# Causal attention in a 2-layer block: query tiles from the last to the first within each pair of heads

### Which function is being tuned?

```python
def _causal_softmax_attention(q, k, v, scale, log_forget_cum=None):
    key_pos = jnp.arange(k.shape[2])
    def block(i, qb, *fq):
        q_pos = i * BLOCK_Q + jnp.arange(BLOCK_Q)            # BLOCK_Q = 128
        logits = jnp.einsum('bhqd,bhkd->bhqk', qb, k).astype(jnp.float32) * scale
        if log_forget_cum is not None:
            logits = logits + fq[0][..., :, None] - log_forget_cum[:, :, None, :]
        mask = key_pos[None, :] <= q_pos[:, None]
        probs = jax.nn.softmax(jnp.where(mask, logits, -jnp.inf), axis=-1)
        return jnp.einsum('bhqk,bhkd->bhqd', probs.astype(v.dtype), v)
```

### Which lines change?

The list of units is reversed. The tiles within a unit, every instruction's shape, the number of instructions, the buffers and the pipeline stay; the first unit of each pair now holds 8 blocks (tile 7) and the last one 7 blocks (tiles 3 and 2). The blocks of the units in order become 8, 7, 8, 6, 7.

```diff
-CAUSAL_UNITS = (((3, 4), (2, 3)), ((4, 5), (0, 1)), ((5, 6), (1, 2)), ((6, 7),), ((7, 8),))
+CAUSAL_UNITS = (((7, 8),), ((6, 7),), ((5, 6), (1, 2)), ((4, 5), (0, 1)), ((3, 4), (2, 3)))
```

### Where does the old version spend its time?

One profiled execution on the slowest core, in us unless ns is written; L12 is line 12 of the kernel. 1 busy time (PEld: TensorE's weight loads), 2 busy tenths in 40 slices (PEclk: granted clock), 3 DMA queues, 4 the chain that ended last, 5 costly groups with the idle time before them and its releaser, 6 DMA issues. The chain is left out here.

```text
span 3957.7 us, 67331 instructions
## 1 busy us (share of the span) xinstructions
PE 3693.3 (93%) x29462; PEld 2793.7 (71%) x29462; DVE 1733.6 (44%) x3002; ACT 1154.9 (29%) x2208; POOL 710.9 (18%) x248
## 2 busy tenths in 40 slices
PE   6899998998999989899889999998999999999998
PEld 5664667886646678778667777776687568887876
DVE  6645546456445364531774555454003253223143
ACT  2436333114363331201644444443110121001011
POOL 2110003121100041122011111110221012322321
PEclk9999899999998999999999999999899999999999
DMA  4131201221212012312110010000213211111112
GB/s 154 46 94 40 64 14 62 76 75 51 89 40 65 16 60 76 129 43 73 51 37 19 25 30 25 25 30 18 80 56 93 86 43 43 54 43 54 43 59 101
DMA packets 190189, 225.78 MB, mean 57 GB/s; under 512 B 20990, under 2 KB 168000, under 8 KB 187080
## 3 DMA queue, kind: packets, MB, share of 16 engines
q1 hardware_dynamic: 189896, 221.47, 16.9%
HBM read 188.89 MB, written 32.56 MB: 56 GB/s over the span
## 5 line engine op out<-in xcount | busy, mean ns | idle before, releaser
L193 POOL CAST weights_high<-weights_value 128x2048 fp32r<-128x2048 f32 x34 | 66.3, 1949 | 1260.9 <-DMA weights_value<-in_w_in_dram 1017.3
L208 PE MATMUL banks<-h_high,weights_high 128*128 128x512 f32 x608 | 242.5, 399 | 8.1 <-PEq L830 5.1
L208 PE MATMUL banks<-h_high,weights_low 128*128 128x512 f32 x608 | 239.3, 394 | 0.0
L208 PE MATMUL banks<-ffn_in_high,ffn_weights_high 128*128 128x512 f32 x512 | 202.7, 396 | 3.4 <-PEq L4153 3.1
L208 PE MATMUL banks<-ffn_in_low,ffn_weights_high 128*128 128x512 f32 x512 | 202.3, 395 | 0.0
L208 PE MATMUL banks<-ffn_in_high,ffn_weights_low 128*128 128x512 f32 x512 | 202.2, 395 | 0.0
L208 PE MATMUL banks<-ffn_weights_high,hidden_high 128*128 128x512 f32 x512 | 199.2, 389 | 0.0
L208 PE MATMUL banks<-ffn_weights_low,hidden_high 128*128 128x512 f32 x512 | 199.2, 389 | 0.0
L208 PE MATMUL banks<-ffn_weights_high,hidden_low 128*128 128x512 f32 x512 | 199.2, 389 | 0.0
L4279 ACT ACTIVATE hidden_value<-banks 128x512 f32<-128x512 f32 x64 | 38.3, 599 | 547.7 <-PE banks L208 547.6
L208 PE MATMUL banks<-h_high_again,pair_weights_high 128*128 128x512 f32 x384 | 179.5, 467 | 7.1 <-PEq L2318 7.1
(11 more groups left out here) (481 smaller groups left out, 9148.1 us busy)
## 6 DMA issues: line engine op xcount, KB each, us to landing
ffn_weights_value<-in_w_ff_dram SPq DMA_DIRECT2D x32, 1024.0 KB, 5.2
weights_value<-in_w_in_dram SPq DMA_DIRECT2D x24, 1024.0 KB, 5.2
attention_scratch<-in_ada_w_dram SPq DMA_DIRECT2D x12, 1024.0 KB, 5.2
pair_weights_value<-in_w_in_dram SPq DMA_DIRECT2D x24, 512.0 KB, 4.0
ndow_weights_value<-in_w_in_dram SPq DMA_DIRECT2D x10, 1024.0 KB, 5.2
weights_value<-in_w_out_dram SPq DMA_DIRECT2D x8, 1024.0 KB, 5.0
gates_value<-in_w_in_dram SPq DMA_DIRECT2D x16, 512.0 KB, 4.6
first_mixed<-in_ada_w_dram SPq DMA_DIRECT2D x6, 1024.0 KB, 5.3
```

The lines of the kernel that those rows point to most:

```text
L193: nc.gpsimd.tensor_copy(high, value).then_inc(rounded, 1)
L208: mm = nc.tensor.matmul(out, x, y, start=(first and i == 0 and j == 0), stop=(last and i == n - 1 and j == 2))
```

### How fast was the old version?

| | before |
|---|---|
| time, median of 3 runs | 3958.15 us (3957.75 to 3960.38) |
| profiled execution | 3959.55 us, span 3957.7 us |
| TensorE busy (PE) | 3693.3 us, 93% |
| VectorE busy (DVE) | 1733.6 us, 44% |
| ScalarE busy (ACT) | 1154.9 us, 29% |
| GpSimd busy (POOL) | 710.9 us, 18% |
| mean granted TensorE clock | 0.971 |
| fox of layer 0, first scores to last product | 113.19 to 193.43 us |
| mla of layer 0, first scores to last product | 460.40 to 561.10 us |

### Faster or slower?

Change in run time: -0.13%.

| | before | after |
|---|---|---|
| median time | 3962.05 us (20 runs, 3957.75 to 3972.09) | 3957.38 us (20 runs, 3948.83 to 3964.68) |
| ratio to before | | 0.9987, 95% interval 0.9981 to 0.9993 |
| profiled execution, span | 3957.7 us | 3952.5 us |
| granted clock of it | 0.971 | 0.974 |
| fox of layer 0, first scores to last product | 80.24 us | 78.32 us |

The 20 runs of before have a median nearly 4 us above that of the first three runs, which stand ahead of the prediction; the ratio compares 20 with 20.

What follows compares the result with a forecast made beforehand. TensorE, busy most of the time in the four causal stages, keeps its total work. Fill and drain, -0.1 + 0.3 us a stage, give about +1 us over four, plus perhaps 1 us per mla stage: 3959 us, 80% between 3950 and 3968.

Steps and rivals of the forecast that it cites:

- the hole stays, so I expect the low stretch to stay too, at the same length: In mla after the first scores: TensorE's idle time remains, so clock 0.50 still lasts from about 468 to 493 us.
- Fill: Start of mla: hole after the first scores some 0.5 us shorter, first scores 0.4 us longer; -0.1 us per stage.
- Drain: End of a stage: last unit about 0.5 us less on TensorE, some 0.8 us more on VectorE and ScalarE; +0.3 us.
- the work under the stretch: mla at clock 0.50: scores cost the same, transposes and products slightly more, perhaps 1 us for each mla stage.
- Clock in fox: Strongest way to slower: a longer hole early in fox draws a long half-clock stretch, some 5 us in each layer, ending at 3968.
- a low stretch that is cut short would give back about as much: In mla, the opposite case: a shortened half-clock stretch gains about as much as the some 5 us feared per layer in fox.

### Why was the prediction wrong?

The prediction was 3959 us, no change; measured were 3957.38 us, and a ratio of 0.9987 (0.9981 to 0.9993), faster. The time lay inside the range. The kernel gained where a loss of 1 to 3 us was summed up. That the time came so near is in part luck: the prediction started from 3958.15 us, the median of three runs, and over 20 runs the kernel before had 3962.05.

**The step that failed** was "the hole stays, so I expect the low stretch to stay too, at the same length". The first half held: in mla TensorE still idles 4.35 us behind the first scores (4.74 before), and the clock still falls to 0.50 (1.2 GHz) there. The second half didn't. In mla of layer 0 the stretch was 27.3 us before (466.9 to 494.2 us, a little longer than the 468 to 493 that the prediction read) and 13.7 us after, which took the stage from 100.70 to 96.31 us; in layer 1 it stayed at 27.3 us and the stage at 101.2 and 101.4 us. The length isn't fixed by the hole that starts it, but depends on how much TensorE does in it and how long it idles, and it differs between executions of one kernel: the kernel before had a mean clock of 0.973 or more in 20 of 81 executions, the changed one in 18 of 20.

**The main cause of the measured gain** is that in mla TensorE works more and idles less within the stretch of half clock, so that the clock comes back earlier in more executions. With mla alone reversed the kernel took 3958.21 us against 3962.59, ratio 0.9990 (0.9981 to 0.9998), and 9 of 11 executions had a mean clock of 0.973 or more; with fox alone reversed it took 3960.80, ratio 0.9995 (0.9986 to 1.0004), and 2 of 11 had. The reversed order puts a unit of 8 blocks first and one of 7 blocks of a single tile second. The first gives 16 transposes for 14 (3.82 for 3.39 us at half clock), the second scores over 7 blocks for 6 (0.25 us more). The third unit's scores start no sooner, 11.80 us after the second's for 11.83, but TensorE works 10.99 us of that time in place of 10.32, and idles 0.81 us in place of 1.51. With only one of the two units new (blocks 7, 7, 8, 6, 8 or 8, 6, 8, 7, 7) the ratio was 0.9997 and 1.0001, both with 1 within the interval, and 1 and 2 of 11 executions had a mean clock of 0.973 or more.

That TensorE's own occupation moves the clock, and not the order as such, was shown with the old order: six transposes of the identity, put where TensorE idled, took the kernel from 3961.78 to 3951.52 us, ratio 0.9976 (0.9967 to 0.9985), and the first stretch to 13.7 us in both layers, with all 11 executions at a mean clock of 0.974 or more. With 32 transposes in the hole behind the first scores and 16 in the next one, the clock was at 1.00 throughout the mla stages in the profiled execution, and they took 93.8 and 93.7 us. In the other direction, about 1.4 us of idle time more in the reversed order left 5 of 11 executions at 0.973 or more and took the time to 3961.22 us, of which 2.7 us are the delay itself. How work and idle time are weighed stays open: 0.5 us of idle time more, at the same work, left 9 of 12 executions at 0.973 or more.

Why the changed kernel keeps the long stretch in layer 1 stays open in part. There the clock fell 7.4 us after the first scores, in layer 0 it fell 6.3 us after them. In all traces of these kernels, a fall after 7.2 to 7.5 us went with 27.3 us of half clock, but for the kernel with six transposes. Where the fall came after 6.3 to 6.5 us, the traces in which TensorE worked 10.32 to 10.74 us from the second unit's scores to the hole ahead of the third's had 27.3 us, and those with 10.95 to 11.54 us of work had 13.7. So the moment of the fall goes with the length beside TensorE's work. No run changed it alone, and none shows what sets it.

The Trainium skill, "TensorE: Matmul & The Clock Gate", section "What's actually happening", has the throttled clock as the default that activity releases, and says that the same kernel runs different numbers of matmuls at low clock from run to run. The traces agree: with the old order in mla, and nothing changed ahead of it but fox, the stretch in layer 0 was 27.3 us in one execution and 13.7 in another. In section "PE-mode transpose" the Trainium skill says, beside durations for bf16, that a transpose doesn't count as busy for the clock in the same way. For the float32 transposes here the measurement decides, and it says otherwise: 32 and 16 of them in the holes kept the clock at 1.00 where it had been at 0.50 for 27.3 us.

**Fill.** Predicted: hole shorter by 0.5 us, first scores longer by 0.4. Measured 0.39 and 0.43 us: right, and the second unit starts 8.66 us after the first for 8.61.

**Drain.** Predicted: 0.5 us less on TensorE, 0.8 us more on VectorE and ScalarE, 0.3 us more in all. Measured from the last unit's scores to the end of the stage: 12.96 to 12.61 us in fox, 15.16 to 14.49 in mla, so 0.35 and 0.67 us less. The term was mis-sized: in the drain stand the transposes and products of the last two units, 6 + 7 blocks in place of 7 + 8, and only the last unit had been counted. In the middle of mla 0.5 us are lost (from the start of the fourth unit to that of the last, 51.5 us in place of 51.0), so that without the clock a stage is nearly level: with the same long stretch mla of layer 1 took 101.44 for 101.19 us. In it the third unit, under the half clock, took 0.4 us more (14.96 for 14.56 us), where the prediction had put perhaps 1 us on the work under the stretch.

**Clock in fox.** The prediction's way to slower was a longer stretch in fox. Fox went the other way, 80.24 to 78.32 and 79.38 to 77.48 us, of which 1.78 and 1.35 us are the third unit at full clock. Those two traces overstate it: over all traces the two fox stages together took 156.8 us reversed (mean of four) and 159.2 us in the old order (mean of five), 2.4 us less. How much of that reaches the whole time isn't resolved. With fox alone reversed the kernel was 1.8 us faster, and its interval holds no change as well as the whole gain; the order 7, 7, 8, 6, 8, with fox at 77.3 and 76.9 us and the long stretch in both mla stages, had a ratio of 0.9997 (0.9988 to 1.0006). So a smaller part of the gain, of 1 or 2 us, may lie in fox, and no run shows that it does. The price of the stretch was named rightly (about 5 us for mla, which the prediction had as "a low stretch that is cut short would give back about as much"), but as a small chance, where by the mean clocks (18 of 20) it is what most executions do.

### What carries over to other kernels?

Where TensorE runs at half clock behind a hole, don't take the length of that stretch as given: ask what the change does to TensorE's work and idle time inside it, since 0.7 us more work in place of idle time went with 13.7 us of half clock in place of 27.3 in most executions, 4.4 us of time each. A change that reorders work without changing it acts first through the units that run right behind a hole. And where a difference is a tenth of a per cent, compare the granted clocks of many executions beside the times: the stage times of two traces put 3.8 us on fox, where the mean of nine traces has 2.4 us and the kernel with fox alone reversed showed no gain clear of noise.

### What was not expected of the hardware?

- The stretches of half clock have few lengths: 3.4, 6.8, 13.7 or 27.3 us in these stages, in all eleven traces.
- TensorE ran without a break for 10.3 us at half clock in mla of layer 0 before (469.01 to 479.33 us), and the clock didn't come back for another 14.9 us.
- Executions of one kernel differ by up to 16 us on the same inputs (3948.83 to 3964.68 for the changed one), and the mean granted clock follows: 2.4 us for each 0.001 over 81 executions.
- Six transposes that compute nothing, 1.43 us of TensorE's time in each of two stages where it idled anyway, made the kernel 10 us faster (3961.78 to 3951.52).
- Less half clock in one stage isn't all kept: with 14 us less in the two mla stages, in the profiled execution with both holes filled by transposes, the median of the whole gained 8.
